# Output and down projection in three column pieces, layer norms by quarters in PSUM, down projection two groups behind

### What does this kernel compute?

```python
def hybrid_mixer(x, ...):
    ...
    return mixed @ w_out

def layer_norm(x, g, b):
    mu = jnp.mean(xf, axis=-1, keepdims=True)
    var = jnp.mean(jnp.square(xf - mu), axis=-1, keepdims=True)
    y = (xf - mu) * lax.rsqrt(var + LN_EPS) * g + b

def swiglu_ffn(x, w_gate, w_up, w_down):
    return (jax.nn.silu(x @ w_gate) * (x @ w_up)) @ w_down

x = layer_norm(DN_ALPHA * x + mix, ln1_g[layer], ln1_b[layer])
x = layer_norm(DN_ALPHA * x + ffn, ln2_g[layer], ln2_b[layer])
```

### What was edited?

The last two chunks of the output projection and the last four of the down projection run piece by piece: columns 0 to 511, 512 to 767, 768 to 1023, each piece in a bank of its own. Earlier chunks go through the same three banks. A down chunk now comes two groups after its hidden features. The layer norms keep the residual sum in PSUM (the last piece of the second one in SBUF), take statistics for each piece, and centre and scale by quarters. In the second norm GpSimd does the last quarter, and there are three stores. In the first norm two low parts of the turned result come between quarters, and the SiLU table load comes after the four copies. There are 30 warming matmuls instead of 56.

```diff
-WARM_START, WARM_LN = 26, 56
+WARM_START, WARM_LN = 26, 30
...
-    s += [("o", 6), ("o", 7), ("ln1",)]
+    s += [("o_last", piece) for piece in range(PIECES)] + [("ln1",)]
     for g in range(GROUPS):
         s.append(("gu", g, 0))
         if g:
             s += [("ht", g - 1)]
         s += [("gu", g, part) for part in range(1, 4)]
         s += [("silu", g)]
-        if g:
-            s.append(("down", 2 * g - 2))
-            if g == GROUPS - 1:
-                s.append(("ht", g))
-            s.append(("down", 2 * g - 1))
-    s += [("down", 2 * GROUPS - 2), ("down", 2 * GROUPS - 1), ("ln2",)]
+        if g >= 2:
+            s += [("down", 2 * g - 4), ("down", 2 * g - 3)]
+    s.append(("ht", GROUPS - 1))
+    s += [("down_last", piece) for piece in range(PIECES)] + [("ln2",)]
     return s
 
 
+PIECES = 3
+COLS = [slice(0, HALF), slice(HALF, HALF + GW), slice(HALF + GW, D)]
+DOWN_LAST = range(2 * GROUPS - 4, 2 * GROUPS)
...
     for g in range(GROUPS):
         units += [("gu", g, part) for part in range(4)]
-        if g:
-            units += [("wd", 2 * g - 2), ("wd", 2 * g - 1)]
-    units += [("wd", 2 * GROUPS - 2), ("wd", 2 * GROUPS - 1)]
+        if g >= 2:
+            units += [("wd", 2 * g - 4), ("wd", 2 * g - 3)]
+    units += [("wd", c) for c in DOWN_LAST]
     index = {u: n for n, u in enumerate(units)}
...
-O_BANKS = [b for b in range(3) if b != BANK["v", 2, ST - 1]]
+O_BANKS = [b for b in range(3) if b != BANK["v", 2, ST - 1]] + [3]
+Y_BANKS = [3, 4, 7]
...
-                    for half in range(2):
-                        cols = slice(half * HALF, (half + 1) * HALF)
-                        sp.wait_ge(ln_done, 4 + half + 1)
+                    for cols, wait_for, count in ((slice(0, HALF), ln_done, 4 + 2), (slice(3 * GW, D), last_done, 1),
+                                                  (slice(HALF, 3 * GW), ln_done, 4 + 3)):
+                        sp.wait_ge(wait_for, count)
                         sp.dma_start(out[:, cols], y[:, cols]).then_inc(stored, 16)
-            sp.wait_ge(stored, 32)
+            sp.wait_ge(stored, 48)
...
+                elif what == "ln2":
+
+                    cols = slice(3 * GW, D)
+                    pool.wait_ge(rows_loaded[1], 32)
+                    pool.wait_ge(std_inverse, 2)
+                    pool.tensor_scalar(y[:, cols], y[:, cols], mv[:, 0:1], std[:, 1:2], ALU.subtract, ALU.mult)\
+                        .then_inc(last_step, 1)
+                    pool.wait_ge(last_step, 1)
+                    pool.tensor_tensor(y[:, cols], y[:, cols], ln_rows[:, 2, cols], ALU.mult).then_inc(last_step, 1)
+                    pool.wait_ge(last_step, 2)
+                    pool.tensor_tensor(y[:, cols], y[:, cols], ln_rows[:, 3, cols], ALU.add).then_inc(last_done, 1)
...
-                    if n == 0:
-
-                        act.activation(table_t[:, :], eps_t[:, :], ACT.Silu)
                     for part in range(4) if n == 0 else ():
                         act.wait_ge(x1_turned, part + 1)
                         act.activation(act_hi[:, 2 * part:2 * part + 2, :],
-                                       ps[:, X1_BANK + part, 0:GW].rearrange("p (k n) -> p k n", k=2), ACT.Copy)\
+                                       ps[:, X1_BANKS[part], 0:GW].rearrange("p (k n) -> p k n", k=2), ACT.Copy)\
                            .then_inc(x1_hi, 1)
+                    if n == 0:
+
+                        act.activation(table_t[:, :], eps_t[:, :], ACT.Silu)
...
-            def layer_norm(n, banks, ready):
-
-                g, b = ln_rows[:, 2 * n, :], ln_rows[:, 2 * n + 1, :]
-                halves = [slice(half * HALF, (half + 1) * HALF) for half in range(2)]
+            def sum_and_stats(n, banks, what):
+
+
                 if n == 0:
                     dve.wait_ge(own_loaded, 16)
                 dve.wait_ge(rows_loaded[n], 32)
-                for half, cols in enumerate(halves):
-                    dve.wait_ge(done, ready[half])
-                    dve.scalar_tensor_tensor(out=y[:, cols], in0=y[:, cols], scalar=ALPHA,
-                                             in1=ps[:, banks[half], :], op0=ALU.mult, op1=ALU.add)\
-                       .then_inc(y_added, 1)
-                    dve.wait_ge(y_added, 2 * n + half + 1)
-                    op = dve.bn_stats(stats[:, half, :], y[:, cols])
+                for piece, cols in enumerate(COLS):
+                    total = y[:, cols] if n and piece == PIECES - 1 else bank_piece(banks, piece)
+                    dve.wait_ge(done, DONE[what, piece])
+                    dve.scalar_tensor_tensor(out=total, in0=y[:, cols], scalar=ALPHA, in1=bank_piece(banks, piece),
+                                             op0=ALU.mult, op1=ALU.add).then_inc(y_added, 1)
+                    dve.wait_ge(y_added, PIECES * n + piece + 1)
+                    op = dve.bn_stats(stats[:, piece, :], total)
                 chain(op)
                 dve.bn_aggr(mv[:, :], stats[:, :, :]).then_inc(ln_stats, 1)
                 dve.wait_ge(ln_stats, n + 1)
-                for half, cols in enumerate(halves):
-                    dve.scalar_tensor_tensor(out=y[:, cols], in0=y[:, cols], scalar=mv[:, 0:1], in1=g[:, cols],
-                                             op0=ALU.subtract, op1=ALU.mult).then_inc(y_centred, 1)
-                    if half == 0:
-                        dve.wait_ge(ln_std, n + 1)
-                        chain(dve.reciprocal(std[:, 1:2], std[:, 0:1]))
-                    dve.wait_ge(y_centred, 2 * n + half + 1)
-
-                    parts = 2 - n
-                    for part in range(parts):
-                        at = slice(cols.start + part * HALF // parts, cols.start + (part + 1) * HALF // parts)
-                        dve.scalar_tensor_tensor(out=y[:, at], in0=y[:, at], scalar=std[:, 1:2], in1=b[:, at],
-                                                 op0=ALU.mult, op1=ALU.add).then_inc(ln_done, 1)
+
+            def centre(n, banks, quarter):
+
+                piece, at = (0, quarter * GW) if quarter < 2 else (quarter - 1, 0)
+                bank = ps[:, banks[piece], at:at + GW]
+                cols = slice(quarter * GW, (quarter + 1) * GW)
+                dve.scalar_tensor_tensor(out=bank, in0=bank, scalar=mv[:, 0:1], in1=ln_rows[:, 2 * n, cols],
+                                         op0=ALU.subtract, op1=ALU.mult).then_inc(y_centred, 1)
+                if quarter == 0:
+                    dve.wait_ge(ln_std, n + 1)
+                    dve.reciprocal(std[:, 1:2], std[:, 0:1]).then_inc(std_inverse, 1)
+                    dve.wait_ge(std_inverse, n + 1)
+                dve.wait_ge(y_centred, 4 * n + quarter + 1)
+                dve.scalar_tensor_tensor(out=y[:, cols], in0=bank, scalar=std[:, 1:2], in1=ln_rows[:, 2 * n + 1, cols],
+                                         op0=ALU.mult, op1=ALU.add).then_inc(ln_done, 1)
+
+            def x1_low(part):
+
+                at = (slice(None), slice(2 * part, 2 * part + 2), slice(None))
+                dve.wait_ge(x1_hi, part + 1)
+                dve.tensor_tensor(act_lo[at], ps[:, X1_BANKS[part], 0:GW].rearrange("p (k n) -> p k n", k=2),
+                                  act_hi[at].bitcast(F32), ALU.subtract).then_inc(x1_lo, 1)
...
-                    layer_norm(0, O_BANKS, [DONE["o", KC - 2], DONE["o", KC - 1]])
-                    for part in range(4):
-                        at = (slice(None), slice(2 * part, 2 * part + 2), slice(None))
-                        dve.wait_ge(x1_hi, part + 1)
-                        dve.tensor_tensor(act_lo[at],
-                                          ps[:, X1_BANK + part, 0:GW].rearrange("p (k n) -> p k n", k=2),
-                                          act_hi[at].bitcast(F32), ALU.subtract).then_inc(x1_lo, 1)
+                    sum_and_stats(0, O_BANKS, "o_last")
+                    centre(0, O_BANKS, 0)
+                    centre(0, O_BANKS, 1)
+                    for quarter in (2, 3):
+                        x1_low(quarter - 2)
+                        centre(0, O_BANKS, quarter)
+                    x1_low(2)
+                    x1_low(3)
 
                 elif what == "silu":
                     g = a[0]
@@ -1014,7 +1042,9 @@
                                       ht_hi[:, g % 2, :].bitcast(F32), ALU.subtract).then_inc(ht_lo_done, 1)
 
                 elif what == "ln2":
-                    layer_norm(1, [Y_BANK, Y_BANK + 1], [DONE["down", 2 * GROUPS - 2], DONE["down", 2 * GROUPS - 1]])
+                    sum_and_stats(1, Y_BANKS, "down_last")
+                    for quarter in range(3):
+                        centre(1, Y_BANKS, quarter)
...
-                elif what == "o":
-
-                    j = a[0]
+                elif what in ("o", "o_last"):
+
                     if st == ("o", 0, 0):
 
                         pe.wait_ge(evac_lo, TASK["v", 2, ST - 2] + 1)
-                    for nh in a[1:] or [j - (KC - 2)]:
```

(65 more changed lines are left out.)

### What does the profiler show before the change?

How to read it: one execution, slowest core, us unless ns; L and a number is a source line. 1 busy time by engine, 2 the same in 40 slices (tenths; PEclk the granted TensorE clock), 3 DMA queues, 4 the chain that set the end, 5 groups by cost and what they waited for, 6 DMA issues and landing times.

```text
span 349.9 us, 5188 instructions; the slowest of 8 cores (343.7 to 349.9 us)
## 1 busy us (share of the span) xinstructions
PE 315.2 (90%) x1868; PEld 269.6 (77%) x1868; DVE 241.3 (69%) x337; ACT 192.5 (55%) x291; POOL 177.6 (51%) x82
## 2 busy tenths in 40 slices
PE   3976899998999699999999897887999899899991
PEld 3854799886798599988989896766888688688881
DVE  2499256656449752247577645758799999999866
ACT  4452276664861452546534435656787577777740
POOL 2246046272555469296520816935267677667600
PEclk9999699999999999999999999999999999999997
DMA  7887533012353050504410296999489999999901
GB/s 154 272 235 232 192 124 120 3 45 75 122 183 118 11 211 33 174 19 162 134 47 5 68 293 239 273 308 374 152 281 311 328 317 334 330 340 325 352 4 60
DMA packets 19678, 64.37 MB, mean 184 GB/s; under 512 B 3260, under 2 KB 3260, under 8 KB 19652
## 3 DMA queue, kind: packets, MB, share of 16 engines
q1 hardware_dynamic: 19652, 64.03, 56.4%
HBM read 63.46 MB, written 0.56 MB: 183 GB/s over the span
## 4 chain that ended last, share of the span: by engine, by line
PE 42%; DVE 21%; issue 14%; ACT 10%; DMA 6%; POOL 5%; SPq 0%; DVEq 0%; ACTq 0%; POOLq 0%
PE ps L1024 11%; PE ps L1026 11%; PE ps L1025 11%; DVE x_t L855 4%; DMA raw<-xt 3%; DMA raw_late<-w_gu 2%; ACT w_hi L650 2%; PE ps L1046 2%; PE ps L1179 2%; POOL x_t L615 2%; DVE k_parts L870 2%; ACT k_parts L664 2%; DVE probs L796 2%; DVE pt_parts L973 2%; DVE probs L804 1%
## 5 line engine op out<-in xcount | busy, mean ns | idle before, releaser
L615 POOL TENSOR_TENSOR w_lo<-raw,w_hi 128x1024 fp32r<-128x1024 f32 (+2 forms) x30 | 74.5, 2486 | 71.7 <-ACT w_hi L650 71.6
L855 DVE TENSOR_TENSOR x_t<-raw,x_t 128x1024 fp32r<-128x1024 f32 (+1 forms) x34 | 55.2, 1632 | 14.5 <-ACT x_t L650 14.5
L1024 PE MATMUL ps<-w_hi,x_t 128*128 128x256 f32 (+1 forms) x192 | 54.5, 284 | 0.5 <-DVE v_parts L892 0.5
L1026 PE MATMUL ps<-w_hi,x_t 128*128 128x256 f32 (+1 forms) x192 | 54.0, 281 | 0.0
L1025 PE MATMUL ps<-w_lo,x_t 128*128 128x256 f32 (+1 forms) x192 | 53.9, 281 | 0.0
L650 ACT ACTIVATE w_hi<-raw 128x1024 fp32r<-128x1024 f32 (+2 forms) x40 | 40.1, 1012 | 23.5 <-PE ps L1026 12.3
L1024 PE MATMUL ps<-x_t,w_hi 128*128 128x512 f32 x96 | 41.1, 429 | 9.1 <-DVE x_t L855 9.0
L650 ACT ACTIVATE x_t<-raw 128x1024 fp32r<-128x1024 f32 (+1 forms) x41 | 40.1, 993 | 13.7 <-DMA raw<-xt 8.3
L1026 PE MATMUL ps<-x_t,w_lo 128*128 128x512 f32 x96 | 39.1, 408 | 0.0
L1025 PE MATMUL ps<-x_t,w_hi 128*128 128x512 f32 x96 | 39.1, 407 | 0.0
L1024 PEld LDWEIGHTS ps<-w_hi,x_t 128*128 128x128 f32 x192 | 36.3, 189 | 0.8 <-DVE v_parts L892 0.7
(11 more groups left out here) (130 smaller groups left out, 729.2 us busy)
## 6 DMA issues: line engine op xcount, KB each, us to landing
raw<-w_gu SPq DMA_DIRECT2D x22, 512.0 KB, 8.4
raw_late<-w_gu SPq DMA_DIRECT2D x22, 512.0 KB, 8.4
raw<-w_feat SPq DMA_DIRECT2D x16, 512.0 KB, 3.6
raw<-w_down SPq DMA_DIRECT2D x14, 512.0 KB, 7.8
raw<-w_out SPq DMA_DIRECT2D x8, 512.0 KB, 4.5
raw_late<-w_down SPq DMA_DIRECT2D x8, 512.0 KB, 8.3
raw<-xt SPq DMA_DIRECT2D x5, 512.0 KB, 5.3
raw<-w_v SPq DMA_DIRECT2D x4, 512.0 KB, 3.4
```

The lines of the kernel that those rows point to most:

```text
L615: pool.tensor_tensor(lo, raw, hi.bitcast(F32), ALU.subtract).then_inc(lo_pool, 1)
L855: dve.tensor_tensor(lo, raw, hi.bitcast(F32), ALU.subtract).then_inc(lo_dve, 1)
L1024: pe.matmul(dst, w[0], v[0], start=first, stop=False)
L1026: return pe.matmul(dst, w[1], v[0], start=False, stop=last)
```

### How long did it take before?

| | |
|---|---|
| time, median of 3 runs | 353.6 us (352.68 to 357.39) |
| span of the profiled execution, slowest core (of 8: 343.7 to 349.9) | 349.9 us |
| busy over the span: TensorE, VectorE, ScalarE, GpSimd | 90%, 69%, 55%, 51% |
| 280 to 320 us: TensorE, VectorE, GpSimd busy; DMA share | 38.79, 39.86, 27.30 us; 0.99 |
| last output matmul to first gate matmul (starts) | 237.73 to 244.70 us |
| first norm: activation table load for SiLU | 1.28 us, from 240.19 us |
| last down matmul starts; end of the span | 342.27 us; 349.9 us |

### Did it help?

The kernel now needs 1.5% more time.

The change made the kernel slower: the ratio to the kernel before is 1.0153, with a 95% interval of 1.0100 to 1.0207. On 353.5 us that is +5.4 us, about 358.9 us. The forecast was 352.3 us with a range up to 354.8 us.

The account below looks back on a forecast made before the run. TensorE was taken to set the pace in the feed-forward part, VectorE in the first norm. Terms -1.6 + 0.6 + 0.5 - 0.5 = -1.0 us gave about 352.6 us, leaned to 352.3 us, range 349.8 to 354.8 us.

Parts of the forecast that it names:

- The lag takes both stops away and gains 1.6 us: Feed-forward part: down projection two groups behind removes TensorE's two stops for the hidden tile's low half; 1.6 of 2.6 us credited.
- DMA and VectorE are the true pace, so both stops return as waits for split weights: Feed-forward part, strongest way to be slower: waits lengthened by the later table load (1.3 us); kernel takes 355.5 us.
- The first norm, +0.5 us: First norm: statistics plus 0.3 us, centring in PSUM minus 0.9 us, costlier quarters and x1 low halves plus 1.1 us.
- Column pieces, +0.6 us: Matmuls in column pieces: up to 0.01 us more for each of 90 pairs (30 chunks, three matmuls each); 0.6 us taken.
- The later load of the activation table, covered by splits in stock: After the first norm's copies: the 1.28 us load delays ScalarE's next splits, but stock covers it.
- The second norm, -0.5 us: Last norm: shorter last piece saves 0.5 us; GpSimd's quarter saves about what its third store costs; minus 0.5 us.

### Why was the prediction wrong?

The kernel got slower by 5.4 us (ratio 1.0153, 1.0100 to 1.0207), and I had forecast 1.2 us faster. The main cause, about half of the loss in the traces, is the two-group lag of the down projection. Added alone to the kernel before, it lengthened the traced part behind the start of the first norm by 2.45 us and took the stretch from the first gate matmul to the last down matmul from 98.0 to 100.5 us on cores whose clock stayed full. The mean span of the cores over all counted runs grew by 2.2 us (348.8 to 351.0 us), the time by 1.6 us (ratio 1.0045, 1.0007 to 1.0084). Taken alone out of the changed kernel, it gave back 2.0 us and left the ratio at 1.0096, so it is not the whole of the loss.

From the kernel with the lag alone one gets to the changed kernel in two more steps. The norms, the column pieces and the later table load together cost 0.8 us by the traces, 0.65 us of it in the two norms. The cut of the warming matmuls from 56 to 30 costs 1.6 us. The three steps add up to the 4.8 us that the traces hold (2.45 + 0.8 + 1.6). How the rest of the time splits is less sure than this sum looks. Over all runs the mean spans give 2.2, 1.8 and 1.5 us, and the ratios (1.0045, 1.0111, 1.0153) give 1.6, 2.3 and 1.5 us, with intervals that overlap. So the step with the norms and the pieces may weigh as much as the lag. Part of what the traces miss there lies ahead of the first norm, where half of the cores of the kernels with pieces lost nearly 1 us at a lower clock.

Point by point:

- **The lag takes both stops away and gains 1.6 us: this step failed.** The two stops (2.6 us) for the low half of the hidden tile did vanish. TensorE then ran ahead to the turn of the next tile and stopped there six times, 3.9 us. Delaying down chunks creates no work for TensorE. A tile stands in ScalarE's and VectorE's lists among the splits of the weights; from the second to the tenth tile both orders took the same time (72.4 and 72.5 us). At both ends a finished tile now stood 2 us behind splits in VectorE's list (0.9 us at the second tile and none at the last in the kernel before). TensorE has two down chunks less to cover its wait at the second tile, and more down work behind the last tile: 6.50 us instead of 5.35 us. I had looked at what a stop waited for, not at what would come next in TensorE's list nor at the two ends of the pipeline.
- **"DMA and VectorE are the true pace, so both stops return as waits for split weights":** this was my strongest way to be slower, at 355.5 us. It was half right. VectorE was full, but the new stops were waits for the hidden tile and not for split weights, and no run shows the DMA engines as the pace. It priced about 2 of the 5.4 us, as it held neither the ends of the pipeline nor the clock. VectorE's load is only part of it: with 8 of 1,024 columns of the down weights' low parts computed, the stops of the one-group order went (94.8 us at full clock on two cores), but the two-group order still took 2.6 us more.
- **The warming matmuls: left out of the sum, though they stood in the diff.** Busy time of TensorE in the 4 us of the norm fell from 2.22 to 1.26 us, and the granted clock then stood at 0.51 and 0.63 in the next two windows of 4 us, about 6.9 us at 1.2 GHz. With 56 matmuls the same norm kept 2.48 us busy and a clock of 1.00 on half of the cores, and the mean stretch from the first gate matmul to the last down matmul was 1.5 us shorter (101.24 against 102.71 us). The Trainium skill, page "TensorE: Matmul & The Clock Gate", section "What's actually happening", says that the throttled state is the default and that activity releases it; the trace agrees. In the kernel before, the same cut of the warming matmuls cost 0.9 us by the traces and nothing measurable in time.
- **The first norm, +0.5 us: right** (6.73 to 7.25 us to the first gate matmul). The longer statistics cost 0.3 us (1.67 to 1.99 us from the first warming matmul to the aggregate), the quarters the rest.
- **Column pieces, +0.6 us: too high for the down projection.** At full clock the stretch from the first gate matmul to the last down matmul is 100.8 us in the changed kernel with 56 warming matmuls and 100.45 us in the kernel before with the lag alone. Of these 0.35 us, 0.3 us lie ahead of the second tile, before the first down chunk. From the last tile to the last down matmul, where four chunks run in pieces, it is 6.54 us against 6.50 us. The pieces of the output projection were not tested alone.
- **The later load of the activation table, covered by splits in stock: put at nothing, and it seems not to have been covered.** In the changed kernel with 56 warming matmuls, against the kernel before with the lag alone, ScalarE began its first split 2.1 us after the first gate matmul instead of 0.3 us, and VectorE its own after 3.2 us instead of 1.5 us. The first hidden tile came 1.5 us later (7.74 against 6.27 us after that matmul) and TensorE stood 1.0 us at its turn. The second tile was 0.3 us later (14.42 against 14.10 us). No run moved the load alone, so that it is the load is read from this order and not shown.
- **The second norm, -0.5 us: wrong sign, +0.3 us.** The shorter last piece did bring 0.5 us: the aggregate ended 1.2 us after the last matmul instead of 1.7 us. But GpSimd's three operations took 1.22, 0.72 and 0.72 us, ended 4.8 us after the last matmul as VectorE's last had before, and one more store stood behind them.

### What carries over to other kernels?

A consumer's lag behind its producer should be set by whoever makes the tile: if TensorE waits while the engine that feeds it is full, a longer lag only moves the wait to the next tile and leaves more work behind the last one. Count what the longest list has left after the last tile, and what covers the wait at the first. Price every constant in a diff, warming matmuls too: what they hold up is seen in the granted clock of the next windows, not in their own row.

### What did the runs show of the hardware that was not expected?

A split of 128x1024 on VectorE took 1.21 us alone and about 3.1 us beside a GpSimd operation (3.10 us at 328.12 us beside one that lasted 3.4 us, 2.35 us for two once GpSimd had stopped). GpSimd's subtract-and-multiply of 256 columns with two scalars from memory took 1.22 us, a plain product of the same width 0.72 us. Centring in PSUM did not stretch beside GpSimd: 0.49 us for 256 columns, where 512 in SBUF had taken 1.77 us beside GpSimd and 0.75 us without it.
